# Latent norms in one stage with the heads' loads, second tile's choice in the stage of the first queries, memory's load and store beside choices

## The chip, the core and the metric

The kernel runs on one core of one Trainium2 chip. The metric is the device time of one execution in microseconds (us); "before" is the kernel as it stands, and the change is judged against it. Engines are named as the profile names them: PE (TensorE), DVE (VectorE), ACT (ScalarE), POOL (GpSimd) and SP (SyncE, which here only issues transfers).

## The reference, cut to what matters

Two transformer blocks run one after the other on 512 tokens of width 1024, in float32. Block one mixes tokens by a latent attention (MLA) and by a recurrent branch (RWKV-7), then adds a PEER layer; block two mixes by three attentions, one of them over 256 memory tokens, and adds a second PEER layer. The parts that the change touches:

```python
# MLA: two latents, each normalized over its width, then expanded to heads
cq = rms_norm(q_a, q_a_norm);   q = (cq @ w_uq)       # 256 wide
ckv = rms_norm(kv_a, kv_a_norm); kv = (ckv @ w_ukv)   # 128 wide
# PEER of block one: 8 heads, 2 x 128 keys, the 16 best sums of 16 x 16
q = (h @ w_query).reshape(B, S, 8, 2, 128)
v1, i1 = top_k(q[..., 0, :] @ sub_keys1.T, 16)
v2, i2 = top_k(q[..., 1, :] @ sub_keys2.T, 16)
top_v, pos = top_k(v1[..., :, None] + v2[..., None, :], 16)
# each token then takes 128 rows of expert_down and of expert_up
# memory of block two
mn = rmsnorm(mem, mem_norm_g)                         # 256 x 1024
mk, mv = split(mn @ w_mem_kv, 2); mk = head_rmsnorm(mk, mem_k_g)
```

## The kernel before, in words

Activations lie transposed in SBUF, channels on the 128 partitions: `xT` is the residual, `hT` the normed input, both 8 chunks by 512 tokens. The program is a sequence of **stages**. A stage is a `Block` in which every engine has its own program; all engines meet at its end before the next stage begins. Within a stage engines wait for one another on semaphores.

The first third is block one's mixer. `build` (L1963) runs the projection `p1`, then `norm_stage` (L408) twice, as `nq` for the two chunks of the query latent and as `nk` for the one chunk of the key-value latent, then `mla_heads_stage` (L638). A norm squares on ACT (L429), sums over channels by a matmul with ones on PE (L440), takes mean, root and reciprocal (DVE L450, ACT L432, DVE L452) and scales (DVE L454). `mla_heads_stage` issues six loads on SP (L664 to L669); PE (L673) and DVE (L708) both wait for all six before their first instruction.

Then come the PEER layers, written by `experts_and_second_mixer` (L1921). Their tokens are handled as 4 tiles of 128 per layer. For every tile 128 expert rows per token are gathered: 1024 **slots** in the two layers together, and a slot is an indirect transfer that POOL issues (L232), one row of 8 KB for each of 128 tokens, into one of 8 buffers. DVE then forms the dot product with the token's row (L298), ACT and DVE the weight (L271, L293, L278), and PE adds the weighted up-row into an accumulator (L252). POOL may issue a slot only when the accumulation eight slots back has freed its buffer.

The order is written out by hand. `Beats` divides a run of slots over the points of a hosting stage: at each point every engine does its own work of the stage and then its share of some slots. `shared_out` (L351) deals the slots of a stretch to the stages in it by the lengths listed in L1934. POOL issues four slots (`AHEAD`) beyond the beat at which the others are.

A tile's slots can start only when its 128 experts are chosen. `Choice` (L1367) does that in 21 pieces on DVE, with scores from PE (L1399) and one exponential on ACT; the last (L1471) announces the tile on the semaphore `chosen`, for which POOL waits at the tile's first slot. The stages around the change run in this order:

- `c0` (`query_stage`, L1514): projects all queries, turns `hT` into token rows (`hrow`), chooses tile 0. It hosts no slots, since none are chosen. SP loads the weight tiles and the keys (L1387, L1388).
- `c1` (`choose_stage`, L1474): loads the keys again, chooses tile 1, hosts the slots dealt to `choose1`.
- `meml` (`load_stage`, L108): SP loads the memory (1 MB) into the first half of `hT`, and waits (L117, L118). Nothing else happens.
- `mn`, `mp`, `mh`, `mt`: norm, projection, head norm and turn of the memory, hosting slots. `mkv` is the second half of `hT`, `mv` a tile of its own.
- `mems` (`load_stage`): SP stores keys and values of the memory to DRAM (2 x 512 KB), and waits.
- `c23` (`choose_stage`): chooses tiles 2 and 3, hosts slots. After it the second block's mixer starts, once per half of the tokens, which loads the memory's keys and values back.

`query_stage` can choose more than one tile: for those after the first it uses `later`, dealt over 21 points per tile, in the same order as `choose_stage` (DVE L1610 to L1613, PE L1574 to L1578, ACT L1590 to L1594). Block two uses it so.

## Time and profile before

| | |
|---|---|
| median of 3 runs | 4500.26 us (4499.76 to 4500.54) |
| the profiled execution, its own time | 4515.62 us |
| its span, first to last instruction | 4513.5 us |
| mean granted TensorE clock over the span | 0.799 of full |
| busy: PE, DVE, ACT, POOL | 71%, 56%, 19%, 25% of the span |
| bytes moved | 1247 MB, of which the gathers 1074 MB |

The profile page gives busy times over the whole span, the span in 40 slices, the DMA queues and the costliest groups of instructions. Shares of the whole say little here, because the stages have different limits; the views used below look at single stretches: the table of windows (busy time of each engine, granted clock and DMA share in a stretch), the timeline of one engine (start, duration, engine, line, operation, and in brackets how long the engine had been idle and what released it), and the DMA issues with their time from issue to landing. Times in the timeline count from the span's start. A group of equal instructions in a row is merged into one line with its count.

### The profile page before, as it was taken

Reading aid. Unit: us, or ns where it says so; the run is one execution under the profiler, and the core shown is the slowest. Engines: PE = TensorE matmul, PEld = TensorE weight load, DVE = VectorE, ACT = ScalarE, POOL = GpSimd, SP = SyncE. Lnnn points to the kernel's source line nnn. Section 1 sums busy time; section 2 is a strip of 40 time slices with the busy share of each in tenths; the row PEclk is TensorE's granted clock in tenths of the full one; section 3 lists DMA queues with packets and bytes.
Section 4 is the critical chain, followed back from the end, with each engine's and each line's share of the span. In section 5 each row is a group of like instructions: output and inputs, shape, how many; then the busy total and the mean of one; then the engine's idle time right before and its main releaser. Section 6 shows DMA issues by size and latency. Waiting matters only on the chain. (4 is left out here: it accounts for less than half of the span.)

```text
span 4513.5 us, 46438 instructions
## 1 busy us (share of the span) xinstructions
PE 3223.3 (71%) x16422; PEld 1618.5 (36%) x16422; DVE 2525.7 (56%) x6260; ACT 856.0 (19%) x2361; POOL 1147.0 (25%) x1028
## 2 busy tenths in 40 slices
PE   4966489786656556596868886686868977656666
PEld 3843388353122111252335552352335542111111
DVE  5547765434744577644744448644644548845554
ACT  1113100110111111113612011112621111111111
POOL 0000000000433344332323324231222324434443
PEclk9988688898768777796789987796889987766666
DMA  4510000111989899896879989685779989999998
GB/s 170 186 59 3 3 1 1 63 61 63 413 336 372 317 418 415 341 401 237 300 269 360 353 309 404 250 364 212 265 268 382 343 314 412 398 377 420 416 420 357
DMA packets 201940, 1247.09 MB, mean 276 GB/s; under 512 B 24620, under 2 KB 29100, under 8 KB 67252
## 3 DMA queue, kind: packets, MB, share of 16 engines
q0 software_dynamic: 147456, 1073.81, 59.8%
q1 hardware_dynamic: 53752, 170.43, 10.4%
q8 instruction: 125, 2.05, 0.2%
q14 instruction: 95, 0.78, 0.0%
q10 hardware_dynamic: 512, 0.03, 0.0%
HBM read 1239.68 MB, written 4.46 MB: 276 GB/s over the span
## 5 line engine op out<-in xcount | busy, mean ns | idle before, releaser
L232 POOL DMA_INDIRECT held_pair<-in_experts,held_expert x1024 | 1146.7, 1120 | 3336.3 <-PE held_acc L252 2115.2
L252 PE MATMUL held_acc<-held_pair,held_diag 64*64 64x512 f32 x8192 | 1420.5, 793 | 605.5 <-ACT held_diag L278 558.7
L298 DVE CUSTOM_DVE_ANT_0 held_pair<-held_pair,held_hrow 128x1024 f32<-128x1024 f32 x1024 | 1247.4, 1223 | 789.3 <-DMA held_pair<-in_experts,held_expert 717.1
L252 PEld LDWEIGHTS held_acc<-held_pair,held_diag 64*64 64x64 f32 x8192 | 275.5, 159 | 1476.1 <-ACT held_diag L278 1244.0
L278 ACT ACTIVATE held_diag<-held_bands,held_weight 128x64 f32<-128x64 f32 x1024 | 347.7, 340 | 1434.1 <-DVE held_weight L293 1425.1
L271 ACT ACTIVATE held_bent<-held_dot 128x2 f32<-128x2 f32 x512 | 104.0, 203 | 777.1 <-DVE held_dot L298 702.3
L1557 PE MATMUL c_ps<-held_hT,c_w 128*128 128x256 f32 (+1 forms) x480 | 146.2, 458 | 0.0
L617 PE MATMUL pgh_ps<-held_hT,pgh_w 128*128 128x256 f32 x608 | 141.0, 385 | 0.0
L617 PE MATMUL p2h_ps<-held_hT,p2h_w 128*128 128x256 f32 x576 | 133.9, 386 | 0.0
L1601 DVE COPY held_room<-c_ps 128x256 f32<-128x256 f32 (+1 forms) x48 | 24.7, 514 | 187.6 <-PE c_ps L1557 187.6
L617 PEld LDWEIGHTS pgh_ps<-held_hT,pgh_w 128*128 128x128 f32 x608 | 112.4, 190 | 41.3 <-issue 27.6
L531 PE MATMUL p_ps<-p_hhi,p_whi 128*128 128x512 f32 x272 | 107.6, 396 | 21.7 <-DVE p_wlo L550 21.7
L617 PEld LDWEIGHTS p2h_ps<-held_hT,p2h_w 128*128 128x128 f32 x576 | 106.5, 190 | 42.3 <-issue 29.2
L1557 PE MATMUL c_ps<-held_hT,held_first_tile 128*128 128x256 f32 (+1 forms) x288 | 97.0, 496 | 32.2 <-PEq L416 32.2
L293 DVE TENSOR_TENSOR held_weight<-held_bent,held_gate 128x2 f32<-128x2 f32 x512 | 79.9, 156 | 62.2 <-ACT held_bent L271 34.1
L1557 PEld LDWEIGHTS c_ps<-held_hT,c_w 128*128 128x128 f32 x480 | 90.1, 192 | 58.4 <-issue 50.7
L533 PE MATMUL p_ps<-p_hhi,p_wlo 128*128 128x512 f32 x272 | 106.6, 392 | 0.0
L532 PE MATMUL p_ps<-p_hlo,p_whi 128*128 128x512 f32 x272 | 106.6, 392 | 0.0
L1399 PE MATMUL c_scores<-c_keys,held_room 128*128 128x128 f32 x256 | 54.3, 348 | 61.4 <-DMA c_iota<-in_iota 52.8
L1339 PE MATMUL mg2h_ps<-held_hT,mg2h_w 128*128 128x256 f32 x256 | 66.9, 413 | 29.0 <-DMA mg2h_w<-in_w_fox_o 29.0
L1557 PEld LDWEIGHTS c_ps<-held_hT,held_first_tile 128*128 128x128 f32 x288 | 59.8, 213 | 72.2 <-issue 65.6
L271 ACT ACT_TABLE_LOAD x63 | 80.8, 1283 | 19.0 <-PEq L1532 17.9
(472 smaller groups left out, 3924.6 us busy)
## 6 DMA issues: line engine op xcount, KB each, us to landing
pgh_w<-in_w_in SPq DMA_DIRECT2D x38, 512.0 KB, 7.8
p2h_w<-in_w_in SPq DMA_DIRECT2D x36, 512.0 KB, 7.8
p_raw<-in_w_in SPq DMA_DIRECT2D x34, 512.0 KB, 3.7
p_w_ada<-in_w_ada SPq DMA_DIRECT2D x16, 1024.0 KB, 6.3
held_pair<-in_experts,held_expert POOLq DMA_INDIRECT x1024, 10.4
held_first_tile<-in_w_in SPq DMA_DIRECT2D x20, 512.0 KB, 8.0
c_w<-in_w_peer_q SPq DMA_DIRECT2D x20, 512.0 KB, 6.8
ada_w<-in_w_ada SPq DMA_DIRECT2D x4, 2048.0 KB, 10.6
```

Of the source, the lines that this page charges most:

```text
L232: pool.indirect_dma_start(self.pair[m % BUFS][:], None, self.layers[t // TT][0], bass.IndirectOffsetOnAxis(ap=self.expert[:, t % TT, s:s + ...
L252: last = pe.matmul(self.sum_of(i)[to * BAND:(to + 1) * BAND], diag[band, :], up[band, turn * WIDE:(turn + 1) * WIDE], start=s == 0, stop=s ...
L271: act.activation(self.bent[:, t % 2, at], self.dot[:, t % 2, at], self.layers[t // TT][1]).then_inc(self.bent_made, 1)
L278: act.activation(self.diag[m % DIAGS][:], self.k.bands[:], ACT.Copy, scale=self.weight[:, t % 2, s:s + 1]).then_inc(self.diag_made, 1)
L293: dve.tensor_tensor(self.weight[:, t % 2, at], self.bent[:, t % 2, at], self.gate[:, t % TT, at], ALU.mult).then_inc(self.weighed, 1)
L298: ins = dve.tensor_tensor_reduce(down, down, self.hrow[:, t % TT, :], 1.0, 0.0, ALU.mult, ALU.add, self.dot[:, t % 2, s:s + 1])
L531: pe.matmul(out, hi, hhi[:, c, :], start=c == 0, stop=False)
L532: pe.matmul(out, hi, hlo[:, c, :], start=False, stop=False)
L533: last = pe.matmul(out, lo, hhi[:, c, :], start=False, stop=c == kc - 1)
L617: last = pe.matmul(ps[n % 4][:, 0:tokens], w[n % WEIGHT_TILES][:, c, :], act_in[:, c, :], start=c == 0, stop=c == kc - 1)
L1339: last = pe.matmul(ps[n % 5][:, 0:tokens], w[i][m % 2][:, c, :], o[:, c, :], start=c == 0, stop=c == kc - 1)
L1557: last = pe.matmul(ps[n % 2][:, 0:tokens], w[n % W][:, c, :], hT[:, c, :], start=c == 0, stop=c == DC - 1)
```

## The change

Four edits, in the order of the program:

1. `nq`, `nk` and the loads of `mla_heads_stage` go into one stage, `latent_norms_stage`. SP issues the six loads at its start, on the semaphore `landed`; ACT squares all three chunks, PE sums into two banks, DVE makes both means, ACT both roots, DVE then both reciprocals and products. `mla_heads_stage` issues no loads; PE and DVE wait there for `landed`.
2. `c0` chooses tiles 0 and 1, with the slots of `choose1` as its `later`; the stage `c1` and its load of the keys are gone.
3. SP loads the memory in `c0`, when the 16 projections are made and the rows turned, and waits there for the landing; the stage `meml` is gone.
4. SP stores the memory's keys and values in `c23`, behind its load of the keys, and waits there; the stage `mems` is gone, and `mv` is held through `c23`.

```diff
@@ -635,14 +635,61 @@
 
-def mla_heads_stage(nc, k, z, g, cq, ckv, w_uq_in, w_ukv_in, qT, kT, v_tp, spare):
+def latent_norms_stage(nc, k, jobs, loads, landed):
+
+    with ExitStack() as stack:
+        r = Room(nc, stack, "nl")
+        whole = sum(src.shape[1] for src, _, _ in jobs)
+        sq, mean, rstd = r.sb("sq", [P, whole, S]), r.sb("mean", [P, 2, S]), r.sb("rstd", [P, 2, S])
+        ss = [r.ps(f"ss{u}") for u in range(2)]
+        sq_ready, ss_ready, mean_ready, root_ready, chain = r.sem("sq_ready", "ss_ready", "mean_ready", "root_ready", "chain")
+        with nc.Block() as block:
+            @block.sync
+            def _(sp):
+                for dst, src in loads:
+                    sp.dma_start(dst, src).then_inc(landed, 16)
+
+            @block.scalar
+            def _(act):
+                at = 0
+                for src, _, _ in jobs:
+                    for c in range(src.shape[1]):
+                        act.activation(sq[:, at, :], src[:, c, :], ACT.Square).then_inc(sq_ready, 1)
+                        at += 1
+                for j in range(2):
+                    act.wait_ge(mean_ready, j + 1)
+                    act.activation(mean[:, j], mean[:, j], ACT.Sqrt).then_inc(root_ready, 1)
+
+            @block.tensor
+            def _(pe):
+                at = 0
+                for j, (src, _, _) in enumerate(jobs):
+                    n = src.shape[1]
+                    for c in range(n):
+                        pe.wait_ge(sq_ready, at + 1)
+                        last = pe.matmul(ss[j][:], k.ones[:], sq[:, at, :], start=c == 0, stop=c == n - 1)
+                        at += 1
+                    last.then_inc(ss_ready, 1)
+
+            @block.vector
+            def _(dve):
+                link = Chain(dve, chain)
+                for j, (_, width, _) in enumerate(jobs):
+                    dve.wait_ge(ss_ready, j + 1)
+                    dve.tensor_scalar(mean[:, j], ss[j][:], 1.0 / width, EPS, ALU.mult, ALU.add).then_inc(mean_ready, 1)
+                for j, (src, _, gain) in enumerate(jobs):
+                    dve.wait_ge(root_ready, j + 1)
+                    link(dve.reciprocal(rstd[:, j], mean[:, j]))
+                    for c in range(src.shape[1]):
+                        dve.scalar_tensor_tensor(src[:, c, :], src[:, c, :], gain[:, c:c + 1], rstd[:, j], ALU.mult, ALU.mult)
+
+
+def mla_heads_stage(nc, k, z, g, cq, ckv, held, landed, count, qT, kT, v_tp, spare):
...
-        w_uq, w_ukv = r.sb("w_uq", [P, 2, MH * QH]), r.sb("w_ukv", [P, MH * (NOPE + VH)])
-        gq, gk = r.sb("gq", [P, QH]), r.sb("gk", [P, QH])
-        pos_i, pos = r.sb("pos_i", [P, TT], I32), r.sb("pos", [P, TT])
-        freq = r.sb("freq", [P, 16])
+        w_uq, w_ukv, gq, gk, pos_i, freq = held
+        pos = r.sb("pos", [P, TT])
...
-            @block.sync
-            def _(sp):
-                sp.dma_start(w_uq[:], w_uq_in.rearrange("(c p) n -> p c n", p=P)).then_inc(loaded, 16)
-                sp.dma_start(w_ukv[:], w_ukv_in).then_inc(loaded, 16)
-                sp.dma_start(gq[:], g["q_norm"].to_broadcast([P, QH])).then_inc(loaded, 16)
-                sp.dma_start(gk[:], g["k_norm"].to_broadcast([P, QH])).then_inc(loaded, 16)
-                sp.dma_start(pos_i[:], g["positions"]).then_inc(loaded, 16)
-                sp.dma_start(freq[:], g["inv_freq"].to_broadcast([P, 16])).then_inc(loaded, 16)
-
             @block.tensor
             def _(pe):
-                pe.wait_ge(loaded, 96)
+                pe.wait_ge(landed, 16 * count)
...
-                dve.wait_ge(loaded, 96)
+                dve.wait_ge(landed, 16 * count)
@@ -1471,12 +1509,13 @@
 
-def choose_stage(nc, name, k, g, gather, qT, keys_in, keys_of, tiles, beats):
+def choose_stage(nc, name, k, g, gather, qT, keys_in, keys_of, tiles, beats, saves):
...
@@ -1485,6 +1524,9 @@
             @block.sync
             def _(sp):
                 choice.load(sp)
+                for dst, src in saves:
+                    sp.dma_start(dst, src).then_inc(saved, 16)
+                sp.wait_ge(saved, 16 * len(saves))
@@ -1511,7 +1553,7 @@
 
-def query_stage(nc, name, k, g, gather, w_dram, hT, qT, tokens, keys_in, keys_of, tiles, rows, beats, later, first):
+def query_stage(nc, name, k, g, gather, w_dram, hT, qT, tokens, keys_in, keys_of, tiles, rows, beats, later, first, load=None):
...
+        reloaded = r.sem("reloaded")
...
@@ -1543,6 +1586,11 @@
                     sp.dma_start(w[n % W][:], w_dram[n]).then_inc(w_ready[n % W], 16)
                     if n == W - 1:
                         choice.load(sp)
+                if load:
+                    sp.wait_ge(made, chunks)
+                    sp.wait_ge(h_turned, len(halves))
+                    sp.dma_start(*load).then_inc(reloaded, 16)
+                    sp.wait_ge(reloaded, 16)
@@ -1822,20 +1870,19 @@
 
-def memory_stages(nc, k, ins, cols, hT, kept_in_dram, beats, first_tile):
-
-    with ExitStack() as memory:
-        a = Room(nc, memory, "mem")
-        mT = hT[:, :, 0:NMEM]
-        mkv, mv = hT[:, :, NMEM:2 * NMEM], a.sb("mv", [P, 4, 2, P])
-        load_stage(nc, "meml", [(mT, ins["memT"].rearrange("(c p) t -> p c t", p=P))])
-        norm_stage(nc, "mn", k, mT, DC, D, cols("mem_norm_g_2"), mT, tokens=NMEM, beats=beats["mn"],
-                   fetch=lambda sp: first_tile.fetch(sp, ins["w_mem_kv"]))
-        project_beside_stage(nc, "mp", ins["w_mem_kv"], mT, DC, DC, mkv, NMEM, beats["mp"], first_tile)
-        head_norm_stage(nc, "mh", ins["row_pick"], [(mkv[:, i, :], cols("mem_k_g"), GD, 1.0, mkv[:, i, :]) for i in range(4)],
-                        tokens=NMEM, beats=beats["mh"])
-        turn_stage(nc, "mt", k, [(tiles_of(mkv[:, 4 + i, :]), mv[:, i]) for i in range(4)], beats=beats["mt"])
-        load_stage(nc, "mems", [(kept_in_dram[:, 0:4, :], mkv[:, 0:4, :]), (kept_in_dram[:, 4:8, :], mv[:].rearrange("p h j n -> p h (j n)"))])
+def memory_halves(hT):
+    return hT[:, :, 0:NMEM], hT[:, :, NMEM:2 * NMEM]
+
+
+def memory_stages(nc, k, ins, cols, hT, mv, beats, first_tile):
+
+    mT, mkv = memory_halves(hT)
+    norm_stage(nc, "mn", k, mT, DC, D, cols("mem_norm_g_2"), mT, tokens=NMEM, beats=beats["mn"],
+               fetch=lambda sp: first_tile.fetch(sp, ins["w_mem_kv"]))
+    project_beside_stage(nc, "mp", ins["w_mem_kv"], mT, DC, DC, mkv, NMEM, beats["mp"], first_tile)
+    head_norm_stage(nc, "mh", ins["row_pick"], [(mkv[:, i, :], cols("mem_k_g"), GD, 1.0, mkv[:, i, :]) for i in range(4)],
+                    tokens=NMEM, beats=beats["mh"])
+    turn_stage(nc, "mt", k, [(tiles_of(mkv[:, 4 + i, :]), mv[:, i]) for i in range(4)], beats=beats["mt"])
 
 
 class Past:
@@ -1930,11 +1977,14 @@
     gather = Gather(r, k, xT, layers)
-    query_stage(nc, "c0", k, ins, gather, ins["w_query"], hT, qT, S, ins["keys1"], keys_of_first, [at(0)], [at(t) for t in range(TT)], Beats(), Beats(), first_tile)
     beats = shared_out(gather, 0, half_done, {"choose1": 62, "mn": 8, "mp": 50, "mh": 12, "mt": 4, "choose": 144})
-    choose_stage(nc, "c1", k, ins, gather, qT, ins["keys1"], keys_of_first, [at(1)], beats["choose1"])
-    memory_stages(nc, k, ins, cols, hT, memory, beats, first_tile)
-    choose_stage(nc, "c23", k, ins, gather, qT, ins["keys1"], keys_of_first, [at(2), at(3)], beats["choose"])
+    query_stage(nc, "c0", k, ins, gather, ins["w_query"], hT, qT, S, ins["keys1"], keys_of_first, [at(0), at(1)], [at(t) for t in range(TT)],
+                Beats(), beats["choose1"], first_tile, load=(memory_halves(hT)[0], ins["memT"].rearrange("(c p) t -> p c t", p=P)))
+    with ExitStack() as stack:
+        mv, mkv = Room(nc, stack, "mem").sb("mv", [P, 4, 2, P]), memory_halves(hT)[1]
+        memory_stages(nc, k, ins, cols, hT, mv, beats, first_tile)
+        choose_stage(nc, "c23", k, ins, gather, qT, ins["keys1"], keys_of_first, [at(2), at(3)], beats["choose"],
+                     [(memory[:, 0:4, :], mkv[:, 0:4, :]), (memory[:, 4:8, :], mv[:].rearrange("p h j n -> p h (j n)"))])
     past = Past(nc, r)
     starts = [half_done, first_layer_done]
     ends = [TT * NJ - AHEAD, (TT + HTILES) * NJ - AHEAD]
@@ -1985,9 +2035,17 @@
                 qT, kT, v_tp = a.sb("qT", [QH, MH, S]), a.sb("kT", [QH, MH, S]), a.sb("v", [P, TT, MH, VH])
-                norm_stage(nc, "nq", k, z[:, Z_QA:Z_KV], 2, 256, cols("q_a_norm"), z[:, Z_QA:Z_KV])
-                norm_stage(nc, "nk", k, z[:, Z_KV:Z_R], 1, 128, cols("kv_a_norm"), z[:, Z_KV:Z_R])
-                mla_heads_stage(nc, k, z, ins, z[:, Z_QA:Z_KV], z[:, Z_KV:Z_R], ins["w_uq"], ins["w_ukv"], qT, kT, v_tp, hT)
+                with ExitStack() as heads:
+                    b = Room(nc, heads, "latent")
+                    landed = b.sem("landed")
+                    held = (b.sb("w_uq", [P, 2, MH * QH]), b.sb("w_ukv", [P, MH * (NOPE + VH)]), b.sb("gq", [P, QH]), b.sb("gk", [P, QH]),
+                            b.sb("pos_i", [P, TT], I32), b.sb("freq", [P, 16]))
+                    loads = [(held[0][:], ins["w_uq"].rearrange("(c p) n -> p c n", p=P)), (held[1][:], ins["w_ukv"]),
+                             (held[2][:], ins["q_norm"].to_broadcast([P, QH])), (held[3][:], ins["k_norm"].to_broadcast([P, QH])),
+                             (held[4][:], ins["positions"]), (held[5][:], ins["inv_freq"].to_broadcast([P, 16]))]
+                    latents = z[:, Z_QA:Z_KV], z[:, Z_KV:Z_R]
+                    latent_norms_stage(nc, k, [(latents[0], 256, cols("q_a_norm")), (latents[1], 128, cols("kv_a_norm"))], loads, landed)
+                    mla_heads_stage(nc, k, z, ins, *latents, held, landed, len(loads), qT, kT, v_tp, hT)
                 items = [(qT[:, h, t * P:(t + 1) * P], kT[:, h, 0:(t + 1) * P], k.causal[:],
                           [v_tp[:, j, h, :] for j in range(t + 1)], h, t, None) for h in range(MH) for t in range(TT)]
                 attention_stage(nc, "mlaa", k, items, MH, VH, oT)
```

## Rows read from the trace of the kernel before

**Rows 1.** The page: DMA's busy tenths in 40 slices of the span.

```profile
DMA  4510000111989899896879989685779989999998
```

**Rows 2.** Table of windows: stretch, busy us by engine, PEclk, DMA share, GB/s.

```profile
1116.50:1282.40 165.90, 88.45 (x464) 21.73 (x464) 117.23 (x361) 26.04 (x87) 72.78 (x62) 0.69 0.96 393
1282.40:1288.20 5.80, 0.00 (x0) 0.00 (x0) 0.00 (x0) 0.00 (x0) 0.00 (x0) 0.50 0.53 181
...
1516.70:1523.00 6.30, 0.00 (x0) 0.00 (x0) 0.00 (x0) 0.00 (x0) 0.00 (x0) 0.50 0.45 169
...
1533.00:1950.00 417.00, 266.93 (x1451) 90.00 (x1444) 290.76 (x846) 73.39 (x249) 173.10 (x151) 0.79 0.97 394
```

**Rows 3.** Timeline of DVE, the two norms and the heads' first instruction.

```profile
277.95 0.69 DVE L450 TENSOR_SCALAR nq_mean<-nq_ss 128x512 f32<-128x512 f32 x1 [2.99 <-PE nq_ss L440]
279.34 3.35 DVE L452 RECIPROCAL nq_rstd<-nq_root 128x512 f32<-128x512 f32 x1 [0.69 <-ACT nq_root L432]
282.73 1.41 DVE L454 SCALAR_TENSOR_TENSOR mix_z<-mix_z,held_columns,nq_rstd 128x512 f32<-128x512 f32 x2
...
291.99 0.75 DVE L454 SCALAR_TENSOR_TENSOR mix_z<-mix_z,held_columns,nk_rstd 128x512 f32<-128x512 f32 x1
300.64 0.21 DVE L709 TENSOR_SCALAR mlah_gq<-mlah_gq 128x96 f32<-128x96 f32 x1 [7.89 <-DMA mlah_freq<-in_inv_freq]
```

**Rows 4.** Timelines of ACT and PE, the two norms.

```profile
275.25 1.15 ACT L429 ACTIVATE nq_sq<-mix_z 128x512 f32<-128x512 f32 x2 [11.79 <-PEq L489]
278.68 0.63 ACT L432 ACTIVATE nq_root<-nq_mean 128x512 f32<-128x512 f32 x1 [2.28 <-DVE nq_mean L450]
...
275.93 1.98 PE L440 MATMUL nq_ss<-nq_sq,held_ones 128*128 128x512 f32 x4 [1.79 <-ACT nq_sq L429]
285.10 2.08 PE L440 MATMUL nk_ss<-nk_sq,held_ones 128*128 128x512 f32 x2 [7.19 <-ACT nk_sq L429]
```

**Rows 5.** Timeline of SP's queue: starts of the stages that begin with a load.

```profile
293.00 0.38 SPq L664 DMA_DIRECT2D mlah_w_uq<-in_w_uq  x1
...
1282.44 0.38 SPq L117 DMA_DIRECT2D held_hT<-in_memT  x1
1288.19 0.33 SPq L195 DMA_DIRECT2D held_first_tile<-in_w_mem_kv  x1
...
1516.73 0.40 SPq L117 DMA_DIRECT2D memory_scratch<-held_hT  x1
...
1523.06 0.33 SPq L1387 DMA_DIRECT2D c_keys<-in_keys  x1
```

**Rows 6.** Timelines of DVE, POOL and PE where tile 0 is chosen and `c1` begins.

```profile
1115.74 0.29 DVE L1471 SCALAR_TENSOR_TENSOR held_expert<-c_found 128x128 uint32<-128x128 f32 x1
...
1124.60 1.25 DVE L298 CUSTOM_DVE_ANT_0 held_pair<-held_pair,held_hrow 128x1024 f32<-128x1024 f32 x1 [1.28 <-DMA held_pair<-in_experts,held_expert]
...
1118.25 1.07 POOL L232 DMA_INDIRECT held_pair<-in_experts,held_expert  x1 [1117.79 <-SPq L1480]
...
1135.22 1.71 POOL L232 DMA_INDIRECT held_pair<-in_experts,held_expert  x1 [7.21 <-PE held_acc L252]
...
1132.93 1.99 PE L252 MATMUL held_acc<-held_pair,held_diag 64*64 64x512 f32 x8 [11.33 <-ACT held_diag L278]
```

**Rows 7.** POOL's first issues after `meml` and after `mems`; PE's first scores in `c23`.

```profile
1295.19 0.93 POOL L232 DMA_INDIRECT held_pair<-in_experts,held_expert  x1 [24.74 <-PE held_acc L252]
...
1529.71 0.94 POOL L232 DMA_INDIRECT held_pair<-in_experts,held_expert  x1 [21.84 <-PE held_acc L252]
...
1526.27 1.22 PE L1399 MATMUL c_scores<-c_keys,held_room 128*128 128x128 f32 x4 [19.94 <-DMA c_iota<-in_iota]
```

**Rows 8.** DMA issues, count, KB, us from issue to landing: the second of the two stores.

```profile
memory_scratch<-mem_mv SPq DMA_DIRECT2D x1, 512.0 KB, 5.5
```

**Rows 9.** Table of windows: two rounds of the recurrence's solve, one tile of tokens each.

```profile
543.40:602.40 59.00, 52.88 (x520) 49.73 (x520) 39.29 (x69) 0.00 (x0) 0.00 (x0) 0.96 0.00 1
602.40:667.20 64.80, 57.52 (x482) 53.56 (x480) 39.26 (x69) 0.00 (x0) 0.00 (x0) 0.84 0.00 1
```

More of the change, by code:

```diff
@@ L653, in mla_heads_stage @@
         pt = [r.ps(f"pt{u}") for u in range(2)]
-        loaded, made, taken, sums, roots, heads, turned, turned_used, reduced, sines, chain = r.sem(
-            "loaded", "made", "taken", "sums", "roots", "heads", "turned", "turned_used", "reduced", "sines", "chain")
+        made, taken, sums, roots, heads, turned, turned_used, reduced, sines, chain = r.sem(
+            "made", "taken", "sums", "roots", "heads", "turned", "turned_used", "reduced", "sines", "chain")
         TWO_PI = 2 * np.pi
@@ L1479, in choose_stage @@
         choice = Choice(r, g, gather, qT, keys_in, keys_of)
+        saved = r.sem("saved")
         with nc.Block() as block:
```

## The prediction

> **What bounds the kernel now.** I read the page's DMA row first [rows 1]: ten of 40 slices with DMA near rest, then thirty at seven to nine tenths. So the span has two parts: up to 1118 us a chain of stages, from then on gathers. For the second part I read the table of windows [rows 2]: while tile 1 is chosen, DMA is busy 0.96 of the time at 393 GB/s, and 0.97 in the stretch after `mems`. There the gathers are the limit, and work that merely overlaps them costs or gives little. But two stretches among these rows have no busy engine and a DMA share of 0.53 and 0.45: `meml` and `mems`. At 181 and 169 GB/s over 5.8 and 6.3 us they move 1.05 and 1.06 MB, which is the memory's load and the store alone. No gather is in flight there, so nothing of the two is hidden.
>
> In the first part I read the timelines where the change cuts. Between the last product of `nk`, which ends at 291.99 + 0.75 = 292.74, and the first instruction of the heads at 300.64, DVE stood 7.89 us waiting for the last load [rows 3]. From the end of tile 0's choice (1115.74 + 0.29 = 1116.03) to POOL's first gather lie 2.2 us [rows 6].
>
> **Part 1, the norms.** A stage boundary costs 0.26 us: 292.74 to SP's first issue in the next stage at 293.00 [rows 3, 5]. The new stage starts like `nq`, with a square at 275.25 [rows 4]. The sums of the first two chunks stay as they were, 275.93 to 277.91; the third follows on PE, 0.99 us for a chunk by `nq`'s row (1.98 for two), 2.08 by `nk`'s, which came after a pause of 7.19 us [rows 4]. PE has no pause here, so I take 0.99: ready at 278.9. DVE makes the first mean from 277.95, the second from about 278.94 to 279.63 (0.69 each), while ACT takes the first root, 278.68 to 279.31 [rows 3, 4]. Then DVE runs without a wait: 3.35 + 1.41 + 3.35 + 0.75, with gaps of 0.03, ends at 288.6 instead of 292.74. That is 4.1 us (3.0 with the slow sum).
>
> The loads now start with the stage. The wait ended 300.64 - 293.00 = 7.64 us after SP's first issue [rows 3, 5]; the same from 275.25 is 282.9, 6 us before the norms end, so nothing of it is left. The heads begin 0.26 us after 288.6, at 288.9. Gain: 300.64 - 288.9 = **11.7 us**, at least 10.6. No gather runs yet, and every later stage follows in series, so the whole of it moves on.
>
> **Part 2, tile 1 in `c0`.** The slots, their order and the points are those of `c1`; only the boundary and the second load of the keys go. Both lie between 1116.03 and the first gather at 1118.25 [rows 6]. Now POOL stands waiting for `chosen` inside the stage. How late it then starts is shown by a gather that waited for PE: 0.3 us after 1132.93 + 1.99 = 1134.92, at 1135.22 [rows 6]. So it starts at 1116.3, **1.9 us** earlier. The bounds are 0.5 (only the boundary goes, and POOL takes as long to start as it did) and 2.2. DVE's first dot product waited 1.28 us for its rows at 1124.60, so it follows the gather, not the keys [rows 6]. The first pieces of tile 1 run on DVE in that gap. The two norms and this part change nothing about how many slots are in flight when the stage ends.
>
> **Part 3, `meml`.** The stage ran from 1282.44 to 1288.19, when `mn` fetches [rows 5]: 5.75 us. In `c0` the load is issued when the projections are done, some 30 us before the first gather, and takes about the 5.75 us of before; what hides it is DVE's choice of tile 0. SP waits there for it, but has nothing behind it; without that cover it would cost the 5.75 again. The boundary itself remains (the last slots in flight must land as before), and what is late next is POOL's first issue in `mn`, which waits for PE as before (24.74 us idle at 1295.19 [rows 7]), now 5.75 earlier. Gain **5.75 us**.
>
> **Part 4, `mems`.** 1516.73 to `c23`'s load of the keys at 1523.06 [rows 5]: 6.33 us. The stores now stand behind the keys on SP's queue, and nothing behind them. The first store went out at 1516.73 and the second landed 5.5 us after its issue [rows 8]; in `c23` the two begin about 0.9 us after the keys, so they end some 6.8 us after the stage's start. POOL's first gather in `c23` comes at 1529.71, 6.65 us after that start [rows 7]: the stores fill a stretch in which the gathers rest. What could suffer is the wait for the keys, which ended at 1526.27 [rows 7]. Bounds: 6.33 (free) and 3.6 (all 1.06 MB at 393 GB/s, 2.7 us, comes on top). I take 6.0, near the free end, since the keys go out first.
>
> By the Trainium skill, page "DMA: Bandwidth & Descriptors", section "Queues, rings and completion order", the 16 DMA engines go round between queues packet by packet, and transfers issued from several engines share them. By it stores that met gathers would cost the 2.7 us; the order of the issues above says that they meet hardly any.
>
> **Sum.** 11.7 + 1.9 + 5.75 + 6.0 = 25.35 us. It is made against the profiled execution, 4515.6 us, whose span is 4513.5. That execution is 15.4 us above the median of the runs; none of the four parts depends on where that comes from, so I take the sum off the median unscaled: 4500.26 - 25.3 = **4475 us**, 0.56% faster.
>
> **The rivals.**
>
> A. *The gathers set the end, so that only part 1 lasts.* For it: DMA shares of 0.96 and 0.97 around the cuts [rows 2]. Against: in `meml` and `mems` it is 0.53 and 0.45 with no gather among it, and POOL stood still for 24.74 and 21.84 us around them [rows 7]; a gap with no gather in flight is lost to a limit set by gathers too. Gain 11.7: 4488.6 us. Chance 0.07.
>
> B. *The moved transfers come out in the open*: the stores delay the keys or the first gathers of `c23` (2.7), or the load of memory outlasts the choice and holds the stage's end (up to 5.75, the change would then not do what it says in part 3). Gain 17 to 22.6: 4478 to 4483 us. Against: some 30 us of cover for the load and 6.65 for the stores. Chance 0.08.
>
> C. *The clock.* PE is granted one of two levels, 2.4 or 1.2 GHz. Two rounds of the same solve took 59.0 us at a mean of 0.96 and 64.8 at 0.84 [rows 9]; such a round falling the other way is 5.8 us, on either side. By the Trainium skill, "TensorE: Matmul & The Clock Gate", section "What's actually happening", the monitor that gates the clock does not start with the kernel, so work that moves in time can meet it otherwise. No run here shows that; three runs within 0.78 us of each other speak against a large effect. One round: 4469 or 4481 us, in the range of the forecast.
>
> D. *Slower, by the clock.* 5.8 us over a difference of 0.12 in about 62 us of a round is 0.48 us per 0.01. From the heads to tile 0's choice lie some 815 us, 13 rounds' length, so 6.3 us per 0.01 of their mean clock if PE bound them all. To lose the 25.3 and 9 us more (0.2%), that mean would have to fall by 0.055, half of the way from the fast round to the slow one, over all of it. The change takes out waits of PE and adds none there, so nothing pushes that way. It would give 4510 us. Chance 0.02.
>
> **How the numbers follow.** The forecast, one round of C on either side included, has 0.83, A 0.07, B 0.08, D 0.02. The forecast's own range: part 1 down by 1.1, part 2 by 1.4, part 4 by 2.4 or up by 0.3, part 2 up by 0.3, with C's 5.8 either way: 4469 to 4485.5 us. I set 4467 to 4485, which holds all but its far end and most of B; A and D lie outside. A run of this kernel can tell a change of 0.2%, 9 us, from none. Faster by more than that is everything but D and a bad end of A with the clock against it: 0.95; within it 0.03; slower 0.02.
>
> **What would show it.** In the changed kernel's trace: the heads' first instruction on DVE at about 288.9 with no wait for DMA; the first gather at about 1104.6 (1116.3 - 11.7), 0.3 us after the choice; the norm of the memory beginning some 19 us earlier than before and directly after the choice of tile 1; the scores of `c23` waiting no longer for the keys than 3.2 us after SP's issue; about 25 us less at 1533 and a constant difference from there to the end. A difference that shrinks after 1533 would mean A; scores or gathers late in `c23` B; rounds of the solve of other length than 59 and 65 us C. The prediction is wrong if the heads still wait for loads, if POOL's first gather keeps its 2.2 us, or if the difference at the end is not that of the stages.

## The result and the profile after

The changed kernel took **4461.84 us** (median of six executions, 4458.60 to 4482.62), the kernel before 4500.40 in the six beside them (4482.31 to 4505.51). The ratio is 0.9925, 95% interval 0.9902 to 0.9948: 23 to 44 us less. Forecast were 4475.0 us in a range of 4467 to 4485: the direction held, and the 25.35 us of the sum lie inside the interval of the gain, but the time lies 5 us below the range. Two executions that lie far from all others, one of the kernel before at 7298 us and one of a kernel with a pause at 4741, are left out of every mean below. The execution that left the profile took 4458.71 us, its span is 4456.8. Its DMA row on the page is nearly that of before [rows 1], the gathers beginning within the tenth slice:

```profile
DMA  4510000213989899886979799785778989999998
```

The four cuts first. The norms and the heads' first instruction, from the timeline of the changed kernel (columns: start, us, engine, line, operation, and in brackets the idle time before it and what ended it):

```profile
275.97 0.38 SPq L650 DMA_DIRECT2D latent_w_uq<-in_w_uq  x1
276.00 1.67 ACT L657 ACTIVATE nl_sq<-mix_z 128x512 f32<-128x512 f32 x3 [11.79 <-PEq L489]
276.68 2.84 PE L670 MATMUL nl_ss<-nl_sq,held_ones 128*128 128x512 f32 x6 [1.79 <-ACT nl_sq L657]
...
278.70 0.69 DVE L679 TENSOR_SCALAR nl_mean<-nl_ss 128x512 f32<-128x512 f32 x1 [2.99 <-PE nl_ss L670]
...
288.26 0.75 DVE L684 SCALAR_TENSOR_TENSOR mix_z<-mix_z,held_columns,nl_rstd 128x512 f32<-128x512 f32 x1
...
289.32 0.21 DVE L747 TENSOR_SCALAR latent_gq<-latent_gq 128x96 f32<-128x96 f32 x1 [0.30 <-PEq L646]
```

From the first square to the heads it is 13.32 us; before it was 25.39 [rows 3, 4]. The 7.89 us of waiting for a load are gone: what stands in the bracket is 0.30 of a stage's start. The sums of three chunks in one go took 2.84 us, 0.95 a chunk where 0.99 was taken.

Tile 0's choice and the first gather, memory's load and the fetch with which its norm begins (timelines of DVE, POOL and SP):

```profile
1052.56 0.38 SPq L1592 DMA_DIRECT2D held_hT<-in_memT  x1
...
1083.14 0.29 DVE L1509 SCALAR_TENSOR_TENSOR held_expert<-c_found 128x128 uint32<-128x128 f32 x1
...
1083.71 1.07 POOL L232 DMA_INDIRECT held_pair<-in_experts,held_expert  x1 [1083.25 <-DVE held_expert L1509]
...
1247.19 0.33 SPq L195 DMA_DIRECT2D held_first_tile<-in_w_mem_kv  x1
```

The gather starts 0.28 us after the choice, where it was 2.2 [rows 6], and its releaser is now the choice. Memory's load is issued 31 us ahead of it, with nothing behind it on SP's queue. From the first gather to the fetch it is 163.48 us against 169.94 [rows 5, 6].

The first choices after memory's norm and projection, from the timelines of SP, PE and POOL, and the same stretch in the table of windows (columns as in [rows 2]):

```profile
1473.79 0.36 SPq L1425 DMA_DIRECT2D c_keys<-in_keys  x1
...
1475.13 0.51 SPq L1528 DMA_DIRECT2D memory_scratch<-mem_mv  x1
1476.85 1.22 PE L1437 MATMUL c_scores<-c_keys,held_room 128*128 128x128 f32 x4 [13.77 <-DMA c_iota<-in_iota]
...
1480.29 0.94 POOL L232 DMA_INDIRECT held_pair<-in_experts,held_expert  x1 [15.67 <-PE held_acc L252]
```

```profile
1473.80:1480.30 6.50, 3.14 (x12) 1.23 (x12) 2.11 (x14) 0.00 (x0) 0.01 (x1) 0.50 0.51 183
1483.60:1900.00 416.40, 268.22 (x1448) 90.32 (x1444) 290.72 (x846) 72.92 (x249) 175.16 (x151) 0.77 0.97 394
```

The 6.33 us between store and keys [rows 5] are gone; the scores start 3.06 us after the keys' issue (3.21 before), the gather 6.50 (6.65) [rows 5, 7]. The stores run in those 6.5 us, at a DMA share of 0.51; after them the gathers have the 0.97 and 394 GB/s that they had [rows 2].

These cuts come to 12.1 + 1.9 + 6.5 + 6.5 = 27.0 us between these two executions. Part 4 is the least steady of them. In a second trace of the kernel before (the first of the experiments below) the stage `mems` (from the store to the load of the keys) is shorter:

```profile
1516.15 0.40 SPq L117 DMA_DIRECT2D memory_scratch<-held_hT  x1
...
1520.79 0.33 SPq L1387 DMA_DIRECT2D c_keys<-in_keys  x1
```

It took 4.64 us there, and 4.64 to 4.66 in seven of the nine traces of kernels that have it; the 6.33 us of the first profile and the 6.71 of one other are the exceptions. So in most executions part 4 is worth 4.8 us. Part 3, from the first gather to the fetch, averages 170.2 us in these nine traces and 164.0 in the nine without `meml`, so 6.2. With these the cuts come to 25.0 us.

But the two profiled spans are 56.7 us apart. The largest piece of the rest is in a stage that the diff does not touch: the solve. Its four rounds in the table of windows, first of the kernel before (its first two are nearly [rows 9]), then of the changed one; the eighth column is TensorE's granted clock:

```profile
666.60:731.40 64.80, 58.39 (x500) 54.60 (x500) 39.25 (x69) 0.00 (x0) 0.00 (x0) 0.84 0.00 1
731.40:796.00 64.60, 56.34 (x480) 52.48 (x478) 39.23 (x68) 0.00 (x0) 0.00 (x0) 0.84 0.00 1
```

```profile
527.90:585.40 57.50, 52.33 (x514) 49.19 (x512) 39.24 (x69) 0.00 (x0) 0.00 (x0) 0.97 0.01 1
585.40:644.10 58.70, 51.42 (x500) 48.09 (x500) 39.24 (x69) 0.00 (x0) 0.00 (x0) 0.97 0.00 1
644.10:704.00 59.90, 52.57 (x500) 49.72 (x500) 39.26 (x69) 0.00 (x0) 0.00 (x0) 0.94 0.01 1
704.00:763.10 59.10, 49.92 (x466) 46.72 (x464) 39.22 (x68) 0.00 (x0) 0.00 (x0) 0.94 0.00 1
```

DVE does the same 39.2 us in every round; what differs is the clock, 0.84 in the long rounds and 0.94 to 0.97 in the others. The solve, from DVE's first product to its last instruction, took 253.2 us before and 235.2 after: 18 of the 56.7 us. Of the 12 that are left, 7 arise behind the load of the keys for tiles 2 and 3, where the traces are 49.3 us apart. That stretch scatters by more than this in any case: from the load to the store of the output it took 2957 to 2982 us in nine traces of kernels with `mems` (mean 2967.0 +- 3.2) and 2964 to 2981 in nine without (2971.2 +- 2.0).

### The profile page after: what moved, and what is told of

Its sections match the earlier page's. It is cut to its first block and busy times, and to the rows that moved or that the text cites. A ratio compares the mean times of both kernels' runs of the same rounds, so it can differ in the third digit from the quotient of the medians.

```text
span 4456.8 us, 46383 instructions
## 1 busy us (share of the span) xinstructions
PE 3179.8 (71%) x16422; PEld 1592.1 (36%) x16422; DVE 2524.9 (57%) x6260; ACT 854.4 (19%) x2361; POOL 1141.8 (26%) x1028
## 5 line engine op out<-in xcount | busy, mean ns | idle before, releaser
L298 DVE DVE_READ_ACCUMULATOR2_ANT held_dot<- 128x1 f32 x1024 | 83.8, 82 | 0.0
## 6 DMA issues: line engine op xcount, KB each, us to landing
ada_w<-in_w_ada SPq DMA_DIRECT2D x4, 2048.0 KB, 10.7
```

The source lines that it names most:

```text
L298: ins = dve.tensor_tensor_reduce(down, down, self.hrow[:, t % TT, :], 1.0, 0.0, ALU.mult, ALU.add, self.dot[:, t % 2, s:s + 1])
```

## The experiments

Theory 1: the four parts give their 25 to 27 us, and which clock an execution gets is chance. Theory 2: the change moves the solve to a moment at which it gets a better clock, a lasting gain. Theory 3: the gathers gain more than the four steps. Means are over all executions that ran together, with their standard error; every length of a solve is that of the one execution that was profiled.

**The two kernels again.**

> The kernel before, unchanged: how far executions of one program scatter. Theory 1 (the extra 13 us of the change's median beyond the 25.3 of its four parts are granted clock that falls differently from execution to execution): times between 4482 and 4516 us, in step with the mean granted clock, and a profile whose two-round stretches of the solve are a mix of 59 and 65 us that differs from the one seen. Theory 2 (the kernel before always loses clock in the solve, because of where its pauses of TensorE lie): times near 4500 us each time, and the solve near 255 us again (from its first product to the next stage).

> The changed kernel, unchanged. Theory 1: a scatter over some 25 us like that of the kernel before, with the median of more executions nearer 4475 than 4462, and in its profile a solve that is not bound to be the 237.6 us seen. Theory 2: the median stays at 4462 us and the solve at 238 us.

> The changed kernel unchanged, a third set of executions. If the sum of the four parts (25.3 us) is the whole systematic gain: a mean 25 to 27 us below the kernel before in this call, about 4469 us, and the 4461.84 us of the first six executions was a lucky draw of the clock. If moving the solve gives a lasting 10 us more: 35 us below, about 4459 us.

Measured: 4496.99 us (12 executions, 4486.70 to 4509.91) for the kernel before, its profile with the same solve of 253.2 us; 4470.10 us and 4463.79 us for the changed one, ratios 0.9942 (0.9920 to 0.9964) and 0.9933 (0.9908 to 0.9957), with solves of 241.0 and 244.2. All executions together:

```
kernel before    121 executions  mean 4495.1  standard deviation 8.8
changed kernel    18 executions  mean 4467.6  standard deviation 9.0
difference                            27.5 +- 2.3
```

So executions do scatter over 40 us, as theory 1 has it, and in step with the clock: over the 115 executions of the kernel before that have it on record, the correlation of time and mean granted clock is -0.71. The three runs of the kernel before that agreed within 0.8 us were a coincidence. But the solve at 253.2 came back exactly, against theory 1, and the changed kernel's was shorter each time. That settles less than it seems: the two profiled executions of the kernel before, 4515.6 and 4509.5 us, are among its slowest, and the three of the changed kernel, 4458.7 to 4463.1, are all below its mean.

**The parts alone.**

```
 part 1:       the norms' stage with the loads, the rest as before
 parts 2 to 4: c0 with tile 1, memory's load and stores moved, the norms as before
 norms only:   latent_norms_stage(..., [], landed), loads issued in the heads' stage
 loads only:   norm_stage("nq", ..., fetch=loads), norm_stage("nk", ...)
```

> Part 1 alone: the latent norms in one stage with the heads' loads, the rest as before. By the steps of the prediction 11.7 us less (12.1 in the changed kernel's trace from the stage's start to the heads): theory 1 says 4500.4 - 12 = 4488 us, ratio 0.9973, with the scatter of the clock around it. Theory 2 (this part sets the solve's clock): 12 + 13 to 18 us less, 4471 to 4476 us, ratio 0.9940 to 0.9945.

> Part 1 alone, unchanged from its first run (six executions, mean 4471.7 us, 24 below the kernel before where 12 were expected). If those six were luck: near 4484 us, and both sets together 15 to 18 us below. If part 1 moves the solve to a better moment in most executions: 4471 us again.

> Parts 2 to 4 alone: tile 1 chosen in the stage of the first queries, memory's load and store beside choices; the norms as before. Theory 1: 13.6 us less (1.9 + 5.75 + 6.0; 14.4 as the trace of the changed kernel has it), 4487 us, ratio 0.9970. Theory 2: the same 4487, since nothing ahead of the gathers changes. Theory 3 (the gathers gain more than the four steps, since slots land earlier all the way): 27 us less, 4473 us, ratio 0.9940.

> Half of part 1: the two norms in one stage, the loads still issued in the heads' stage. By the steps of the prediction the norms give 4.1 us and the wait of 7.9 us for the loads stays: 4492 us if moments do not matter (theory 1); anywhere from 4478 to 4500 if they do (theory 2).

> The other half: the norms in two stages as before, the heads' loads issued at the start of the first. By the steps of the prediction 7.6 us less: 4488 us under theory 1, 4474 to 4496 under theory 2.

Measured against the 4495.1: part 1 23.4 us less in the first six executions and 14.6 in the next twelve, together 17.5 +- 2.3 (ratios 0.9933 and 0.9974); parts 2 to 4 15.0 +- 2.0 (0.9964, 0.9948 to 0.9981); the norms 3.3 +- 3 and the loads 10.7 +- 3. Forecast were 11.7, 13.65, 4.1 and 7.6. Each is within two standard errors of its forecast but part 1, which is 2.5 above; its two halves add up to 14, which is not. In the traces of the halves the heads begin 20.95 and 17.80 us after the first square, where it was 25.39: 4.4 and 7.6 us, as forecast. In the profile of parts 2 to 4 the first gather follows the choice by 0.28 us and the fetch follows the gather by 164.3 us, 5.6 less than before. Theory 3's 27 us did not come.

**Moving the moment.** A stage with one reciprocal of 206 or 466 columns, ahead of the heads:

```diff
+pause_stage(nc, k, "pz", 206)
 mla_heads_stage(...)
```

> The changed kernel with a pause of about 1.7 us ahead of the heads (a stage with one reciprocal on DVE of 206 columns, its output used by nobody). From the first load of the solve to the finishing stage's first load the three executions with the norms in two stages took 259.8 to 260.1 us, those with one stage 241.6, 247.4 and 255.1. Theory 1 (which clock the solve gets is chance, execution by execution): 1.7 us more than the changed kernel, some 4470 us, and a solve of any of these lengths. Theory 2 (it hangs on the moment at which the stages begin, so part 1 took out 12 us and moved the solve to a better moment): the solve is back at 255 to 260 us, and the time near 4483 us.

> The kernel before with the same pause of 1.7 us ahead of the heads: nothing is gained anywhere, only the moment of all that follows is later. Theory 1: 1.7 us slower, 4498 us, the solve at 260 us or at whatever chance gives. Theory 2: the solve falls to 242 to 255 us and the kernel becomes faster for the pause, 4483 to 4493 us.

> The changed kernel with a pause of twice that length, 3.4 us (466 columns). Theory 1: 3.4 us slower than the changed kernel, 4472 us, with any solve. Theory 2: if a moment that is 1.7 us off is the worst one, one that is 3.4 us off is nearly as good as the changed kernel's own: the solve at 242 to 250 us again, and 4472 us.

Measured: 4475.31 us with a solve of 247.1; 4495.90 with 236.6; 4474.69 with 253.2. (What is expected here counts the solve from load to load, which is some 6.5 us more.) The means moved by 7.4, -0.2 and 4.0 us, each within some two standard errors of the length of its pause, as theory 1 has it. The second solve is 16.6 us shorter, as theory 2 has it, but the twelve executions are not faster: the profiled one took 4478.9 us, 16 below their mean of 4494.9. The third is theory 2's miss: the longer pause gave the longest solve. The pause does not arrive as itself: the next load on SP's queue, that of the stage after the attention, went out at 433.1 us in the changed kernel, at 438.5 with the pause of 1.7 us and at 439.6 with that of 3.4.

**Eight solves in one execution.** To see what decides, without a second execution:

```diff
+for n in range(8):
+    pause_stage(nc, k, f"pz{n}", 8 + 56 * n)
     rwkv_solve_stage(nc, f"rsolve{n}", k, ...)
```

> The changed kernel with the solve run eight times in a row (it only overwrites its own scratch and output, so the result stays), each behind a pause stage on DVE that is 0.36 us longer than the last. Eight samples of the solve in one execution; from its first DVE product to its last one the nine traces so far gave 252.9, 252.9, 252.9, 252.8, 248.4, 246.8, 240.7, 236.4 and 234.9 us. Theory 1 (the clock that an execution gets): all eight alike within 2 us. Theory 2 (the moment at which the solve starts): the lengths within this one execution spread over the same 235 to 253 us, and the pauses, though longer each time, make some shorter. The time is about 4462 + 7 x 250 = 6210 us.

Measured: 244.5, 251.7, 247.0, 257.8, 247.4, 247.0, 247.1 and 251.7 us, and 6279.74 us for the execution, 70 more than expected: a solve with its loads, pause and stage ends takes 258 us from start to start, not 250. The rounds of the third solve and of the sixth, from the table of windows:

```profile
1046.80:1108.40 61.60, 55.67 (x498) 52.11 (x498) 39.27 (x68) 0.00 (x0) 0.00 (x0) 0.89 0.00 1
1108.40:1170.30 61.90, 55.91 (x502) 52.34 (x500) 39.28 (x69) 0.00 (x0) 0.00 (x0) 0.89 0.00 1
1170.30:1229.30 59.00, 52.96 (x514) 50.02 (x514) 39.30 (x69) 0.00 (x0) 0.00 (x0) 0.96 0.00 1
1229.30:1293.90 64.60, 55.45 (x466) 51.44 (x464) 39.23 (x68) 0.00 (x0) 0.00 (x0) 0.85 0.00 1
1825.00:1886.70 61.70, 55.77 (x500) 52.22 (x500) 39.30 (x69) 0.00 (x0) 0.00 (x0) 0.89 0.00 1
1886.70:1948.40 61.70, 55.73 (x498) 52.18 (x498) 39.23 (x68) 0.00 (x0) 0.00 (x0) 0.89 0.00 1
1948.40:2007.40 59.00, 52.91 (x515) 50.29 (x513) 39.26 (x68) 0.00 (x0) 0.00 (x0) 0.96 0.01 1
2007.40:2072.00 64.60, 55.52 (x468) 51.49 (x464) 39.25 (x68) 0.00 (x0) 0.00 (x0) 0.85 0.00 1
```

They are 778 us apart and alike round for round; the second and the eighth (57.5, 64.8, 64.8, 64.6) are such a pair too. So the length is no property of the execution, which refutes that half of theory 1: the same work takes 244 to 258 us within one. That the moment of the start decides it fits the two pairs, but no run sets that moment by itself. A round of 64.8 us is often followed by another; in both traces of the kernel before, the three rounds after the first take 64.8, 64.8 and 64.6 us.

**Why the clock falls.** Two falls in the second round of the kernel before, in stretches of 2 us from the table of windows (columns: stretch, its length, busy PE, PEld, DVE, ACT, POOL, then the granted clock):

```profile
606.00:608.00 2.00, 0.00 (x0) 0.00 (x0) 2.00 (x5) 0.00 (x0) 0.00 (x0) 1.00 0.00 0
608.00:610.00 2.00, 0.08 (x1) 0.08 (x1) 2.00 (x5) 0.00 (x0) 0.00 (x0) 0.75 0.00 0
610.00:612.00 2.00, 2.00 (x9) 2.00 (x10) 0.47 (x1) 0.00 (x0) 0.00 (x0) 0.50 0.00 0
...
650.00:652.00 2.00, 0.97 (x23) 0.83 (x20) 1.76 (x3) 0.00 (x0) 0.00 (x0) 1.00 0.00 0
652.00:654.00 2.00, 2.00 (x17) 1.87 (x17) 0.45 (x2) 0.00 (x0) 0.00 (x0) 0.85 0.00 0
654.00:656.00 2.00, 2.00 (x12) 1.76 (x11) 0.00 (x0) 0.00 (x0) 0.00 (x0) 0.50 0.00 0
```

Both falls to half follow waits of TensorE for DVE: the first a wait of 4.22 us ahead of step 5 of the round, the second a stretch around steps 23 to 25 with waits of 0.78 and 1.03 us, in which TensorE was busy for 0.97 of 2 us. Such a wait does not always bring a fall. In the changed kernel's second round, around the same steps:

```profile
632.00:634.00 2.00, 0.97 (x27) 0.83 (x23) 1.44 (x3) 0.00 (x0) 0.00 (x0) 1.00 0.00 0
634.00:636.00 2.00, 2.00 (x18) 1.86 (x18) 0.79 (x2) 0.00 (x0) 0.00 (x0) 1.00 0.00 0
```

So equal work can keep the clock or lose it. To test whether the waits are the cause, products that nobody reads were put there:

```diff
+filler = {5: 24, 23: 6, 25: 6}.get(step, 0)
+if filler:
+    pe.wait_ge(taken, n - 7)
+    for f in range(filler):
+        pe.matmul(bank[n % 8][:, 0:P], k.ident[:], k.ident[:], ...)
```

> The changed kernel, with products that nobody reads put into TensorE's pauses in the solve: 24 of them (128x128 by 128x128 of the identity, some 2.9 us at the full clock) ahead of step 5, where it waits 4.3 us for DVE in each round, and 6 (0.7 us) ahead of steps 23 and 25, into a bank that the next step overwrites. If the clock in the solve falls because of these pauses, and only the moment decides which of them count: all four rounds at 57.5 to 59 us, the solve near 235 us (241 or less) whatever the moment, and a median of 4458 to 4464 us. If the fall comes from something else: rounds of 59 to 65 us as before, the fillers cost 0 to 3 us a round, and the median is 4468 to 4480 us.

> The kernel before with the same fillers. If they hold the clock: a solve near 235 us where it was 253, 12 to 18 us less than the kernel before (about 4480 us), and the distance to the changed kernel with fillers is the sum of the four parts alone, 25 to 27 us. If not: 4495 to 4508 us.

Measured: 4458.90 us (ratio 0.9916, 0.9894 to 0.9938) and 4483.47 us (0.9969, 0.9952 to 0.9986); their means are 23.3 us apart. The rounds of the kernel before with fillers:

```profile
541.80:601.50 59.70, 59.18 (x584) 56.25 (x584) 39.27 (x68) 0.00 (x0) 0.00 (x0) 0.99 0.01 2
601.50:660.90 59.40, 57.97 (x572) 54.77 (x570) 39.27 (x68) 0.00 (x0) 0.00 (x0) 1.00 0.00 1
660.90:720.30 59.40, 57.96 (x572) 54.79 (x570) 39.26 (x69) 0.00 (x0) 0.00 (x0) 1.00 0.01 2
720.30:779.70 59.40, 56.16 (x540) 52.90 (x536) 39.26 (x69) 0.00 (x0) 0.00 (x0) 0.99 0.00 1
```

The clock stays up and no round of 65 us is left: a solve of 238 us where it was 253, and a mean 12.4 us lower. The length alone would not show it, since a pause gave a solve of 236.6; but no round shown without fillers has a clock above 0.97. So the waits are the cause of most of the solve's loss. The Trainium skill, "TensorE: Matmul & The Clock Gate", section "A second HAM failure mode: psum-queue depth-cycling", tells of a kernel whose clock oscillates because TensorE pauses briefly between groups of products; with these rounds at 0.99 to 1.00 once the pauses are filled, the trace agrees with it.

One fall is left that this does not explain. In the changed kernel with fillers the first round is still long (63.5 us, clock 0.90) and the solve takes 242.2 us, just over the 241 expected. The stage begins at the half clock (0.50 in its first 2 us), but so does the solve of the rounds above, whose first took 59.7. What is added here is a fall late in the round:

```profile
580.00:582.00 2.00, 2.00 (x19) 1.73 (x18) 0.00 (x0) 0.00 (x0) 0.00 (x0) 1.00 0.00 0
582.00:584.00 2.00, 2.00 (x12) 1.88 (x12) 0.00 (x0) 0.00 (x0) 0.00 (x0) 0.55 0.00 0
```

The table shows TensorE busy in the whole of the 22 us ahead of it, the fillers of steps 23 and 25 among that; in the second round, behind the same work, the clock stays at 1.00. What set this fall off is open.

The size of a filler was wrong by two: 24 of them took 5.63 us, not 2.9. They held step 5 up by 1.3 us a round, not by the 0.7 that is said below: it begins 6.66 us after the group of products ahead of it, and 5.38 without them.

**Shorter fillers, and masks loaded a stage ahead.**

```diff
+filler = {5: 14, 23: 3, 25: 3}.get(step, 0)
 rwkv_turn_stage, SP:
+sp.dma_start(masks[:], g["masks"][0:4]...).then_inc(landed, 16)
```

> The changed kernel with shorter fillers (14, 3 and 3: the 24 took 5.63 us, not the 2.9 expected, and held step 5 up by 0.7 us a round) and, in the manner of part 1, four of the solve's five masks loaded in the stage ahead of it (the solve waited 3.45 us for its loads). If the clock is held as before: rounds of 58.7 us, the solve's first product 3 to 3.5 us sooner after the end of the stage ahead, 4452 to 4455 us, some 5 us below the kernel with the long fillers (mean 4459.4) and 13 below the changed kernel. If 14 are too few to hold the clock: rounds of 64.8 us among them again, and 4458 to 4468 us.

> The kernel before with the same fillers and masks, for the distance of the two without the solve's clock in it. The four parts alone: 25.3 us (23.3 by the means of the two kernels with long fillers): 4477 to 4481 us if the fillers hold the clock here too. If the change also has a lasting effect on the clock elsewhere: a distance of 30 us or more.

Measured: 4451.23 us (0.9919, 0.9903 to 0.9934), the lowest of all: its mean of 4451.8 +- 1.5 is 15.8 below the changed kernel's. On the kernel before 4473.62 us (0.9961, 0.9946 to 0.9976). They lie 0.8 and 3.4 us below what was expected. The solve's first product follows the end of the stage ahead by 0.8 us, not 4.2. But 14 fillers hold the clock less well: rounds of 57.8, 60.1, 59.3 and 57.4 us at 0.93 to 0.99 in the changed kernel, and two of 61 us in the other. What the masks gave and what the shorter fillers gave was not measured apart.

The two pairs give the change without most of the solve's clock in it: 4482.7 - 4459.4 = 23.3 +- 2.9 us and 4474.1 - 4451.8 = 22.4 +- 2.7. No lasting effect of 30 us shows.

**The order on SP's queue.** Memory's stores ahead of the keys in the stage of tiles 2 and 3:

```diff
-choice.load(sp)
 for dst, src in saves:
     sp.dma_start(dst, src).then_inc(saved, 16)
+choice.load(sp)
```

> The changed kernel with memory's two stores ahead of the loads of the keys on SP's queue in the stage of the choices of tiles 2 and 3, to price the order that part 4 rests on. In the changed kernel the scores start 3.06 us after the first issue of the stage, POOL's first gather 6.5 us after it. If the order is what hides the stores: the scores start 5.5 to 8 us after the first issue and the first gather 2.5 to 5 us later than it did. If not: scores at 4 us (two more issues of 0.45 us) and the first gather at 7.4 us. In both the total changes by less than the executions scatter.

From the timelines of SP, PE and POOL of that kernel:

```profile
1485.61 0.40 SPq L1527 DMA_DIRECT2D memory_scratch<-held_hT  x1
...
1486.60 0.93 SPq L1425 DMA_DIRECT2D c_keys<-in_keys  x1
...
1492.15 1.22 PE L1437 MATMUL c_scores<-c_keys,held_room 128*128 128x128 f32 x4 [17.01 <-DMA c_iota<-in_iota]
...
1495.59 0.94 POOL L232 DMA_INDIRECT held_pair<-in_experts,held_expert  x1 [18.91 <-PE held_acc L252]
```

Scores 6.54 us after the first issue and the gather 9.98: 3.5 us later than in the changed kernel. The order is what hides the stores. The one execution took 4469.77 us, which says nothing of 3.5 us.

## Why the prediction was right and wrong

The mechanisms held. **Part 1** was forecast at 11.7 us and gave 12.1 in the trace, **part 2** 1.9 as forecast, **part 3** 5.6 to 6.5 for 5.75, **part 4** 6.5 for 6.0 between the two profiles: the keys were not held up at all. But the sentence that "none of the four parts depends on where that comes from", the slowness of the profiled execution, is not borne out: its `mems` was one of the two long ones, and in most executions part 4 is 4.8 us. That the sum still agrees, 25.0 for 25.35, is in part luck, since parts 1 and 3 make good what part 4 lacks.

Rival A falls: by it parts 2 to 4 give nothing, and alone they gave 15.0 +- 2.0. Behind them the second of the last windows of the four cuts has the DMA share that it had, and the stretch from there to the end is 4.2 +- 3.8 us longer in the traces without `mems`, so that a few us given back are not excluded. Rival B falls: the load is issued 31 us ahead of the first gather, the stores behind the keys. Its price was real, 3.5 us where 2.7 was taken, as the stores put first show. D did not occur. C did: rounds of the solve had other lengths than 59 and 65 us, the sign that was named for it, and with them the first gather came at 1083.7 us and not at 1104.6, and the difference at 1533 was 49 us and not 25. The sum of 25.35 us stands between what the executions give, 27.5 +- 2.3, and what the pairs with fillers give, 22.9 +- 2.

What failed is the step from the sum to the time, and it is one claim used twice: that "three runs within 0.78 us of each other speak against a large effect" of the clock. The 13.2 us between 4475.0 and 4461.84 are 5.2 of the base, 2.2 of the gain (27.5 for 25.35, not clear of noise) and 5.8 by which the median of those six executions lies below the mean of all 18, which is luck.

First, the **base**. The sum was taken off 4500.26 us. The kernel before has a mean of 4495.1 with a deviation of 8.8; the profiled execution at 4515.6 was the sign of it that the prediction set aside. 4495.1 - 25.35 is 4469.8, inside the range.

Second, the **size of rival C**. It was counted as one round of the solve, 5.8 us. The rows showed a round at either length; it is three rounds of four, 18 us between the two profiles, and the solve is not all of it: the stretch of 2957 to 2982 us behind the load of the keys scatters by as much. That work which moves in time can get another clock, of which the prediction said that no run showed it, the eight solves do show.

The Trainium skill, "TensorE: Matmul & The Clock Gate", section "What's actually happening", says that what the ramp to the full clock costs varies from run to run and is under 1% of a typical span. Here the clock falls again within the rounds of the solve, so the loss is more than one ramp. The scatter between executions, 8.8 us, is 0.2% of the span, and a third of the change. Even without any change a median of six executions with a deviation of 9 us is uncertain by 4 to 5 us, and the difference of two such medians by more. A range reaching some 12 us each way from the forecast was wanted; 8 were given downward.

A reading beside the sum was loose: of the thirty slices called "seven to nine tenths" two are at six and one at five, and of the ten "near rest" two are at four and five. Nothing hangs on it.

Whether part 1 also moves the solve to a better moment for good is **open** in its size. For it: the solve was 253.2 us in all three profiles with the norms of before and no pause or other edit ahead of it (two of the kernel before, one of parts 2 to 4, which at 4480.8 us was a usual execution of its kernel), and 235 to 246 in the four of the changed kernel (the one with the stores first among them); part 1 alone gained 17.5 us for 12. And fillers took 12.4 us off the kernel before but 8.2 off the changed one, so some 4 us of the solve's loss may have gone with the change, with an error as large. Against much more: 27.5 us in all is within one standard error of the 25.35, and the other profiled executions were slow ones of the kernel before and fast ones of the changed one. A good moment is not to be aimed at from the heads, as the two pauses show.

## What to carry to other kernels

Loads that a stage waits for belong into the stage ahead, and a transfer that no gather accompanies belongs beside work that waits for something else; behind what that stage needs first on the same queue. Where TensorE alternates with another engine, look at its granted clock round by round before a sum is taken off a time: one profile and three runs do not show how executions scatter. And where a pause costs the clock, products that nobody reads can be worth as much as a cut: here 8 to 12 us for a few lines.

## What the runs showed of the hardware that was not expected

The length of one round of the solve is often one of a handful of values, 57.5, 58.7, 59.0, 59.9, 61.6 and 64.8 us, which return to within 0.2 us in different executions and kernels, and their order repeats too (59.0, 64.8, 58.7, 64.7 in a kernel with a pause and again in the seventh of the eight solves). Heads that begin 2.0 us later (289.3 and 291.3) were followed by the next load on SP's queue 5.4 us later (433.1 and 438.5); the granted clock of the stretch between has a mean of 0.86 in the one and 0.83 in the other. In one round with fillers the clock fell to half though the table shows TensorE busy in the 22 us ahead of it. And with 1.06 MB of stores issued 1 us ahead of it, the keys' load on the same queue had the scores wait until 5.55 us after its issue, where 3.06 do.
